# The last pair of experts and the final norm of a hybrid decoder step: second result rows added by TensorE, norm weights spread earlier

**Profiler page.** How to read it: one execution, slowest core, us unless ns; L and a number is a source line. 1 busy time by engine, 2 the same in 40 slices (tenths; PEclk the granted TensorE clock), 3 DMA queues, 4 the chain that set the end, 5 groups by cost and what they waited for, 6 DMA issues and landing times.

```text
span 844.5 us, 11935 instructions
## 1 busy us (share of the span) xinstructions
PE 783.3 (93%) x4952; PEld 611.3 (72%) x4952; DVE 315.7 (37%) x524; ACT 255.8 (30%) x445; POOL 79.2 (9%) x125
## 2 busy tenths in 40 slices
PE   4999999999999999999999999999999997987882
PEld 4999888999998899999999998876433332332230
DVE  6423255665264451212265554145121121111127
ACT  5316344554401143421322121221233131311212
POOL 3000001000203210000000000111211111110002
PEclk9999999999999999999999999999899998999996
DMA  8421231112416443133125229677999999999964
GB/s 247 120 89 54 97 99 50 51 50 62 164 50 207 143 150 100 55 96 100 51 82 180 100 65 422 262 284 281 335 391 421 417 420 419 421 412 408 411 271 142
DMA packets 68600, 172.74 MB, mean 205 GB/s; under 512 B 12451, under 2 KB 41635, under 8 KB 58246
## 3 DMA queue, kind: packets, MB, share of 16 engines
q1 hardware_dynamic: 61558, 153.82, 49.2%
q0 software_dynamic: 6992, 18.21, 5.9%
HBM read 161.50 MB, written 17.90 MB: 212 GB/s over the span
## 4 chain that ended last, share of the span: by engine, by line
PE 78%; DMA 12%; SPq 4%; DVE 3%; issue 2%; ACT 1%; POOLq 0%; POOL 0%; ACTq 0%; DVEq 0%
PE ps L1797 51%; DMA wgu<-w_up 7%; PE ps L2163 7%; PE ps L2181 4%; DMA wd<-w_down 2%; PE ps L1872 2%; SPq L440 2%; DMA y<-moe_results 2%; SPq L449 1%; PE ps L1933 1%; PE ps L2154 1%; PE ps L2116 1%; PE ps L1992 1%; PE ps L2081 1%; DMA moe_results<-yb,slotd 1%
## 5 line engine op out<-in xcount | busy, mean ns | idle before, releaser
L1797 PE MATMUL ps<-xh,wh 128*128 128x288 f32 x800 | 175.5, 298 | 1.1 <-ACT vlo L906 1.1
L1797 PE MATMUL ps<-xh,wl 128*128 128x288 f32 x800 | 173.5, 295 | 0.0
L1797 PE MATMUL ps<-xl,wh 128*128 128x288 f32 x800 | 173.3, 295 | 0.0
L1157 DVE TENSOR_TENSOR wl<-raw,wh 128x2048 fp32r<-128x2048 f32 x36 | 83.0, 2305 | 173.3 <-ACT wh L797 173.2
L2163 PE MATMUL ps<-wgu,gx 128*64 128x512 f32 x512 | 117.9, 611 | 16.7 <-DMA wgu<-w_up 15.9
L1797 PEld LDWEIGHTS ps<-xh,wh 128*128 128x128 f32 x800 | 129.3, 188 | 4.5 <-issue 4.2
L1797 PEld LDWEIGHTS ps<-xh,wl 128*128 128x128 f32 x800 | 129.4, 188 | 0.0
L1797 PEld LDWEIGHTS ps<-xl,wh 128*128 128x128 f32 x800 | 129.3, 188 | 0.0
L2163 PEld LDWEIGHTS ps<-wgu,gx 128*64 128x64 f32 x512 | 39.2, 141 | 91.7 <-issue 90.6
L797 ACT CAST wh<-raw 128x2048 fp32r<-128x2048 f32 x36 | 68.7, 1907 | 56.1 <-PE ps L1797 30.8
L2181 PE MATMUL ps<-wd,hT 128*64 128x512 f32 x256 | 60.2, 614 | 9.2 <-DVE hT L1678 8.2
(11 more groups left out here) (347 smaller groups left out, 957.8 us busy)
## 6 DMA issues: line engine op xcount, KB each, us to landing
wd<-w_down SPq DMA_DIRECT2D x32, 1024.0 KB, 19.9
raw<-w_in SPq DMA_DIRECT2D x26, 1024.0 KB, 5.3
wgu<-w_gate SPq DMA_DIRECT2D x22, 1024.0 KB, 18.4
wgu<-w_up SPq DMA_DIRECT2D x22, 1024.0 KB, 22.7
wgu<-w_gate SPq DMA_DIRECT2D x20, 512.0 KB, 12.6
wgu<-w_up SPq DMA_DIRECT2D x20, 512.0 KB, 19.4
raw<-w_gla_out SPq DMA_DIRECT2D x4, 1024.0 KB, 5.3
raw<-w_o SPq DMA_DIRECT2D x4, 1024.0 KB, 5.1
```

The costliest lines, as they stand in the source:

```text
L1157: tt(wl[par][:, :], raw[par][:, :], wh[par][:, :].bitcast(F32), ALU.subtract).then_inc(lo_ready, 1)
L1797: last.append(mm(out, left(a, k), right(b, k, o), start=k == 0 and n == 0, stop=k == k_tiles - 1 and n == 2))
```

**Old kernel.**

| what | us |
|---|---|
| median of 3 runs | 844.67 |
| lowest to highest | 843.04 to 846.08 |
| the profiled execution's own time | 846.37 |
| its span in the profile | 844.5 |
| TensorE busy (matmul) | 783.3 (93%) |
| VectorE busy | 315.7 (37%) |
| ScalarE busy | 255.8 (30%) |
| GpSimd busy | 79.2 (9%) |

**Computes.**

```python
def hmoe(xn, ...):                      # 4 groups of 8 experts; top-1 group, top-2 expert of each token
    g_prob = softmax(xt @ w_group_router + b_group_router); g_top, g_idx = top_k(g_prob, 1)
    e_sel = the 8 expert logits of the chosen group
    e_top, e_idx = top_k(softmax(e_sel), 2)
    weights = g_top * (e_top / sum(e_top))
    for each expert e of a token: y += weights * ((silu(x @ w_gate[e]) * (x @ w_up[e])) @ w_down[e])

def trunk(x, ...):
    h = x + mixer(rmsnorm(x, norm_mix), ...)     # short gated conv and gated linear attention
    h = h + hmoe(rmsnorm(h, norm_ffn), ...)
    return rmsnorm(h, norm_final), new_conv, new_gla
```

**Modification.** The second rows of tiles 0, 3 and 4 are no longer added by VectorE: TensorE multiplies them with the identity and accumulates in the PSUM banks of the last pair's rows, ahead of those rows for tiles 0 and 4 and behind them for tile 3. VectorE keeps the adds of tiles 1 and 2, the latter after the adds from PSUM of tiles 0 and 1. The spreading of the norm's weights moves from behind the last pair's down product to the place ahead of its gate and up product, into banks 4 and 5 instead of 6 and 7, and the wait for their load moves with it; ScalarE's copy moves ahead of the branch for extra blocks.

```diff
--- before.py
+++ after.py
@@ -336,6 +336,7 @@
         yo = [sb(f"yo{i}", [P, D]) for i in range(2)]
         assert place[0] <= slot_at[6] + SLOT
 
+        SUM_FIRST, SUM_LAST = (0, NPT), (NPT - 1,)
         ps = ctx.enter_context(nc.psum_tensor("ps", [P, 8, 512], F32))
         pair = [ps[:, 0:2, :], ps[:, 2:4, :]]
         TB, UB = 4, 6
@@ -1106,6 +1107,8 @@
                     block_t(i + 2)
                 silu(i + 1)
                 residual_rows(i + 1)
+            act.wait_ge(lp_full, 1)
+            copy(nlb[:, :].rearrange("p (a c) -> p a c", a=2), ps[:, TB:TB + 2, :]).then_inc(nm_in, 1)
 
             nx = act.value_load(xinfo[0:1, XB:XB + 1], min_val=0, max_val=XP)
             c.sync()
@@ -1121,8 +1124,6 @@
                         act.activation(si[:, :], ps[:, 0, 0:DE], ACT.Silu, scale=xg[0][:, D:D + 1]).then_inc(e_si, 1)
                         residual(yb[0], xg[0], curf[:, 0:1], e_xm)
 
-            act.wait_ge(lp_full, 1)
-            copy(nlb[:, :].rearrange("p (a c) -> p a c", a=2), ps[:, UB:UB + 2, :]).then_inc(nm_in, 1)
             for i in range(NT):
                 n = ND if i == NPT else P
                 act.wait_ge(hf_ready, i + 1)
@@ -1760,14 +1761,12 @@
                 hv = y2[i][0:n, 0, :].rearrange("p (a c) -> p a c", a=2)
                 tt(hv, hv, ps[0:n, b:b + 2, :], ALU.add).then_inc(hf_ready, 1)
 
-            for i in range(3):
-                add_rows(i)
+            add_rows(1)
             add_last_pair(0)
-            add_rows(3)
             add_last_pair(1)
             dve.wait_ge(nm_in, 33)
+            add_rows(2)
             last_norm(dve, 0)
-            add_rows(4)
             add_last_pair(2)
             last_norm(dve, 1)
             for i in range(3, NT):
@@ -2231,6 +2230,15 @@
                     pe.wait_ge(wd_in[e % SLOTS], 16 * (e // SLOTS + 1))
                 down(hT[i % 2], [wd[e % SLOTS] for e in (2 * i, 2 * i + 1)]).then_inc(dn_full, 1)
 
+            def norm_rows():
+
+                pe.wait_ge(gx_ready, NP)
+                pe.wait_ge(hot_last, 2)
+                pe.wait_ge(nm_in, 32)
+                for o in range(2):
+                    ins = mm(ps[:, TB + o, :], ones_row[:, :], nlb[0:1, o * 512:(o + 1) * 512], start=True, stop=True)
+                ins.then_inc(lp_full, 1)
+
             pe.wait_ge(lg_ready, NT)
             experts_t(0)
             experts_gate_up(0)
@@ -2246,6 +2254,8 @@
                 experts_down(i)
                 if i == 0:
                     experts_t(2)
+                if i == NP - 2:
+                    norm_rows()
                 if i + 1 < NP:
                     experts_gate_up(i + 1)
 
@@ -2253,6 +2263,7 @@
             nx = pe.value_load(xinfo[0:1, XB:XB + 1], min_val=0, max_val=XP)
             with pe.If(nx > 0):
                 pe.wait_ge(yb_ready, NP)
+                pe.wait_ge(nm_in, 33)
                 with pe.Fori(0, XP) as j:
                     with pe.If(nx > j):
                         pe.wait_ge(e_xg, j * 16 + 16)
@@ -2266,21 +2277,35 @@
                         down(hT[0], wd[0:2]).then_inc(e_y, 1)
                         pe.wait_ge(e_yb, j + 2)
 
-            pe.wait_ge(hot_last, 2)
-            pe.wait_ge(nm_in, 32)
-            for o in range(2):
-                ins = mm(ps[:, UB + o, :], ones_row[:, :], nlb[0:1, o * 512:(o + 1) * 512], start=True, stop=True)
-            ins.then_inc(lp_full, 1)
-            pe.wait_ge(yb_ready, NP)
-            for t in range(NT):
+            def second_rows(t, start):
+
                 n, b = ND if t == NPT else P, 2 * (t % 4)
-                if t == 3:
-                    pe.wait_ge(nm_in, 33)
-                if t >= 4:
-                    pe.wait_ge(hf_ready, t - 3)
+                pe.wait_ge(x_in[t], 32)
+                for o in range(2):
+                    ins = mm(ps[0:n, b + o, :], ident[0:n, 0:n], y2[t][0:n, 1, o * 512:(o + 1) * 512],
+                             start=start, stop=not start)
+                return ins
+
+            def last_pair_rows(t):
+
+                n, b = ND if t == NPT else P, 2 * (t % 4)
                 for o in range(2):
                     ins = mm(ps[0:n, b + o, :], hot_l[t][:, 0:n], yb[(NP - 1) % 2][:, o * 512:(o + 1) * 512],
-                             start=True, stop=True)
+                             start=t not in SUM_FIRST, stop=t not in SUM_LAST)
+                return ins
+
+            second_rows(0, True)
+            pe.wait_ge(yb_ready, NP)
+            pe.wait_ge(hot_last, 1)
+            for t in range(NT):
+                if t == 2:
+                    pe.wait_ge(nm_in, 33)
+                if t == NPT:
+                    pe.wait_ge(hf_ready, t - 3)
+                    second_rows(t, True)
+                ins = last_pair_rows(t)
+                if t in SUM_LAST:
+                    ins = second_rows(t, False)
                 ins.then_inc(lp_full, 1)
```

**Estimate beforehand.** The prediction took TensorE's wait for the late norm-weights load, then its added products in the tail, as the bound. The last add 5.7 us later plus 2 us for the restart led to a forecast of 852.0 us, range 843.5 to 856.0.

**Outcome.** The edit cost 1.1% of the run time.

The changed kernel took 855.09 us (median of 4, 853.98 to 855.71) against 845.38 us (median of 4, 843.04 to 847.89) for the kernel before, runs of both taken together: a ratio of 1.0108, 95% interval 1.0083 to 1.0133. It is slower, by 9.7 us. The profiled execution took 855.06 us with a span of 853.3 us.

The account below looks back on a forecast made before the run.

Parts of the forecast that it names:

- The small load lands behind the large ones: Ahead of the last gate and up product: the 4 KB norm-weights load lands about 813.6 us; TensorE idles some 12 us.
- At full clock the spread and the product would take 9 us: Last pair on TensorE: spread 813.7 to 815.5 us, then gate and up product 7.2 us, ending at 822.7.
- The restart at 1.2 GHz: TensorE after its idle wait: restarting at half speed adds an estimated 2 us.
- Its reading of the fall: End of the earlier trace: granted clock averaging 0.84 over 828 to 832 means about 2.7 us idling brings half speed.
- From the product's end to the combined rows: After the last gate and up product: 7.1 us as before, so combined rows come at 829.8 instead of 818.8 us.
- From there 12.3 us to the last add: Tail: seven pairs of TensorE products at 1.75 us need 12.3 us; last add begins at 842.2, against 836.56.
- the 7.7 us that the sum added: Whole change: last add 5.7 us later, plus an estimated 2 us for the restart at 1.2 GHz.
- What follows the last add: Kernel end, behind the last add from PSUM: unchanged from before the change.
- The strongest other side: Small load lands before 803, spread costs 0.7 us, tail shortens 3.9 us: 841 us; chance of faster overall 0.17.
- The gain counted on: Tail on VectorE, if the small load lands early: the adds saved shorten its chain by about 3.9 us.

**Why the prediction was right in its cause and 3 us short.**

The main cause of the loss is the wait for the load of the final norm's weights. The change put the spread of these weights ahead of the last pair's gate and up product, on an engine that works in order, but left their 4 KB load last in the weight queue. In the changed kernel that load took 17.48 us behind two loads of 1 MB, TensorE idled 12.27 us, and the last pair came late. (Of these 12.27 us some 2.8 are not new: before the change TensorE idled 1.40 and 1.41 us there for the pair's own weights.) With only the issue of this load moved ahead of the last ten weight loads, the changed kernel took 843.19 us instead of 855.09. With the spread moved but without the sums in PSUM it took 856.82 us; with the sums but without the moved spread, 843.06 us. So the loss belongs to the moved spread and its load, and the sums on TensorE are worth a gain of about 0.3% (ratio 0.9969, 0.9944 to 0.9994).

Point by point:

- *The small load lands behind the large ones, at about 813.6 us, so TensorE idles some 12 us.* Right. It landed at 811.47 in an execution that was 2.2 us ahead there, and the idle time was 12.27 us.
- *At full clock the spread and the product would take 9 us.* Right: with TensorE kept busy by throw-away products in the wait they took 1.98 and 7.09 us, 9.0 from start to end.
- *The restart at 1.2 GHz costs 2 us more, an estimate.* This term was mis-sized. In the changed kernel the granted clock fell at about 804 us and did not rise until about 821.2, so the spread (from 811.60) and most of the product ran at half speed: 13.7 us instead of 9.0, that is 4.7 us. The prediction saw the fall, from the idle time at the end of the trace before, but had no row for the return, and guessed it too early. (Its reading of the fall was a little off too: 0.84 over 828 to 832 puts it at 830.7, 2.4 us and not 2.7 after TensorE stopped at 828.3; in the changed kernel 4.8 us passed between the stop at 799.3 and the fall.) The Trainium skill, "TensorE: Matmul & The Clock Gate", section "What's actually happening", states that the throttled clock is the default and activity releases it; the trace agrees in kind, with 9.6 us of work at 0.50 before the release here.
- *From the product's end to the combined rows 7.1 us.* Right: 825.33 to 832.40.
- *From there 12.3 us to the last add, TensorE's seven pairs of products being the limit.* Nearly: 832.40 to 845.33 is 12.9 us, and the last add's wait was ended by TensorE. These 0.6 us and the 2.7 missing from the clock's term make up the gap between the 7.7 us that the sum added (5.7 and the estimated 2) and the 11.0 measured in the trace.
- *What follows the last add is unchanged.* Right: 844.5 - 836.56 = 7.94 us before, 853.3 - 845.33 = 7.97 after.
- *The strongest other side: the load comes early, no wait, three adds fewer on VectorE, about 841 us.* It did not happen, and it was priced 2 us too low: with the load issued early the kernel took 843.19 us, and the gain over before is not settled there (ratio 0.9983, 0.9962 to 1.0005). The gain counted on was 3.9 us; three adds by their rows are 3.7, and from the 15th pair's result to the last add that kernel gained 2.7, with a fall of the clock that made its last gate and up product 1.7 us longer (8.78 against 7.09 us).

The loss in the trace, 11.0 us from the 15th pair's result to the last add, is smaller than the delay of the last pair: its rows were combined 832.40 - 799.38 = 33.0 us after the 15th pair's weighting began, against 818.78 - 801.62 = 17.2 before, 15.9 us later. These 15.9 are 9.5 of new idle time (12.27 less 2.81), 1.7 of the spread and product at full clock (9.0 against two halves of 3.65), and 4.7 of low clock. The other 4.8 us were slack and savings. Before the change the tail waited for the result rows to be read back from HBM (VectorE idled 3.3 us for them between 818 and 828 us); in the changed kernel they had all landed, and VectorE had three adds of 1.2 us fewer to do.

**What to carry to other kernels.**

When work on an in-order engine is moved earlier, move the loads that it waits for by at least as much: look up in the trace where each was issued and what stood ahead of it in its queue, since these 4 KB landed only when the 2 MB issued ahead of them did. Price the wait twice, as idle time and as the low clock behind it; the second came to 4.7 us here, on top of 12.3 of idle time, of which 9.5 were new. And try the parts of a change apart: the sums alone were a gain that the moved spread hid.

**What the runs showed that was not expected.**

- The clock's return took long. After 12.27 us of idle TensorE, work resumed at 811.60 and the granted clock rose at about 821.2, after 9.6 us of work; with the spread alone moved it resumed at 811.27 and the clock rose at about 820.4 (0.70 over 818 to 822), after 9.1. With the small load issued early, the clock fell after a gap of 1.55 us, while TensorE was busy, and was back within 4 us. The runs do not tell what sets the moment.
- Such falls come elsewhere too: the 15th pair's down product took 5.35 us instead of 3.65 in two of the profiled executions (with the spread alone moved, and with TensorE kept busy in the wait). The 15th pair's result was started anywhere from 798.73 to 804.64 us in the six profiled executions, ahead of the place where TensorE's work differs, so a difference of 2 us is read from the stretch around that place rather than from the span.
